# The end of a mixture-of-experts kernel: the last expert's left half matrices in quarters, and the last norm of one token tile closed by TensorE

**Profile.** How to read it: one execution, slowest core, us unless ns; L and a number is a source line. 1 busy time by engine, 2 the same in 40 slices (tenths; PEclk the granted TensorE clock), 3 DMA queues, 4 the chain that set the end, 5 groups by cost and what they waited for, 6 DMA issues and landing times.

```text
span 773.6 us, 12439 instructions
## 1 busy us (share of the span) xinstructions
PE 742.0 (96%) x4408; PEld 453.2 (59%) x4409; DVE 344.2 (44%) x854; ACT 253.9 (33%) x539; POOL 27.8 (4%) x56
## 2 busy tenths in 40 slices
PE   8999999999999999999999999999999998898894
PEld 6978789998889999943333333333333332333331
DVE  7687566545768777674212221223213221211205
ACT  5665534546767555431011101111111101101111
POOL 3032000000001000000000000000000000000000
PEclk9999999999999999999999999999999999999998
DMA  9895414335040865999999999999999999999994
GB/s 281 316 346 218 163 55 154 135 145 218 2 190 29 327 268 233 427 364 427 428 424 430 424 428 424 430 422 432 429 424 429 427 424 430 430 421 431 424 423 170
DMA packets 39075, 251.42 MB, mean 325 GB/s; under 512 B 6177, under 2 KB 13426, under 8 KB 24194
## 3 DMA queue, kind: packets, MB, share of 16 engines
q1 hardware_dynamic: 38896, 250.93, 79.0%
q10 hardware_dynamic: 146, 0.04, 0.0%
HBM read 249.91 MB, written 1.05 MB: 324 GB/s over the span
## 4 chain that ended last, share of the span: by engine, by line
PE 70%; SPq 17%; DMA 6%; DVE 5%; issue 1%; ACT 1%; POOL 0%; DVEq 0%; ACTq 0%; POOLq 0%
PE ps L2262 27%; PE ps L1844 8%; PE ps L1846 8%; PE ps L1845 8%; DMA down_x<-in_w_down_e_dram 5%; SPq L608 3%; SPq L627 3%; PE ps L2210 2%; SPq L593 2%; PE ps L1921 2%; PE ps L2217 1%; PE ps L2198 1%; SPq L605 1%; DVE xc L1224 1%; SPq L590 1%
## 5 line engine op out<-in xcount | busy, mean ns | idle before, releaser
L2262 PE MATMUL ps<-raw,xg 128*64 128x512 f32 x512 | 116.6, 608 | 8.0 <-DMA raw<-in_w_gate_e_dram 5.4
L1844 PE MATMUL ps<-hi_h,whi 128*128 128x272 f32 (+1 forms) x384 | 111.5, 290 | 0.4 <-DVE wlo L1141 0.3
L1846 PE MATMUL ps<-hi_h,wlo 128*128 128x272 f32 (+1 forms) x384 | 109.3, 285 | 0.0
L1845 PE MATMUL ps<-lo_h,whi 128*128 128x272 f32 (+1 forms) x384 | 109.1, 284 | 0.0
L1141 DVE TENSOR_TENSOR wlo<-raw,whi 128x512 fp32r<-128x512 f32 x128 | 82.6, 686 | 38.3 <-ACT whi L769 37.6
L2262 PEld LDWEIGHTS ps<-raw,xg 128*64 128x64 f32 x512 | 37.8, 140 | 84.1 <-issue 75.5
L769 ACT CAST whi<-raw 128x512 fp32r<-128x512 f32 (+1 forms) x128 | 74.1, 618 | 14.5 <-PE ps L1846 12.3
L1844 PEld LDWEIGHTS ps<-hi_h,whi 128*128 128x128 f32 x384 | 72.3, 188 | 4.3 <-issue 2.5
L1846 PEld LDWEIGHTS ps<-hi_h,wlo 128*128 128x128 f32 x384 | 72.4, 188 | 0.0
L1845 PEld LDWEIGHTS ps<-lo_h,whi 128*128 128x128 f32 x384 | 72.3, 188 | 0.0
L2262 PE MATMUL ps<-gate_x,xg 128*64 128x512 f32 x256 | 56.9, 594 | 6.4 <-DMA gate_x<-in_w_gate_e_dram 6.4
(11 more groups left out here) (368 smaller groups left out, 1174.2 us busy)
## 6 DMA issues: line engine op xcount, KB each, us to landing
raw<-in_w_down_e_dram SPq DMA_DIRECT2D x16, 2048.0 KB, 32.2
gate_x<-in_w_gate_e_dram SPq DMA_DIRECT2D x15, 2048.0 KB, 31.3
raw<-in_w_in_dram SPq DMA_DIRECT2D x28, 1024.0 KB, 9.1
raw<-in_w_gate_e_dram SPq DMA_DIRECT2D x14, 2048.0 KB, 35.1
raw<-in_w_up_e_dram SPq DMA_DIRECT2D x14, 2048.0 KB, 36.4
down_x<-in_w_down_e_dram SPq DMA_DIRECT2D x8, 2048.0 KB, 35.8
up_x_right<-in_w_up_e_dram SPq DMA_DIRECT2D x16, 1024.0 KB, 36.4
up_x_left<-in_w_up_e_dram SPq DMA_DIRECT2D x8, 2048.0 KB, 35.6
```

The costliest lines, as they stand in the source:

```text
L1844: mm(o, w1, hi[:, k, c0:c0 + n], start=(k == 0), stop=False)
L1845: mm(o, w1, lo[:, k, c0:c0 + n], start=False, stop=False)
L1846: last = mm(o, w2, hi[:, k, c0:c0 + n], start=False, stop=(k == KB - 1))
L2262: last = mm(ps[r0:r0 + SLOTS, bank_no, :], lhs[:, k % 4, k // 4, :], w[:, k % 2, 512 * c:512 * c + 512], start=(k == 0), stop=(k == KB - 1))
```

**Starting point.**

| what | value |
|---|---|
| median of 3 runs | 775.91 us (775.72 to 776.21) |
| the profiled execution | 775.38 us, span 773.6 us |
| PE busy | 742.0 us (96%) |
| DVE busy | 344.2 us (44%) |
| ACT busy | 253.9 us (33%) |
| GpSimd (POOL) busy | 27.8 us (4%) |
| DMA moved | 251.42 MB, mean 325 GB/s |
| chain that ended last, by engine | PE 70%, SyncE's queue 17%, DMA 6%, DVE 5% |

**Task.**

```python
def layer_norm(x, g, b):
    xf = x.astype(jnp.float32)
    mu = jnp.mean(xf, axis=-1, keepdims=True)
    var = jnp.mean(jnp.square(xf - mu), axis=-1, keepdims=True)
    y = (xf - mu) * lax.rsqrt(var + LN_EPS) * g.astype(jnp.float32) + b.astype(jnp.float32)
    return y.astype(x.dtype)
...
    for e in range(N_EXPERTS):          # 16 experts, group-limited top 2 of them per token
        h = jax.nn.silu(xt @ w_gate[e]) * (xt @ w_up[e])
        y = y + combine[:, e:e + 1] * (h @ w_down[e]).astype(f32)
...
        h = layer_norm(DN_ALPHA * h + ffn, ln2_g[l], ln2_b[l])
    return h[:, LEAD:]
```

**Patch.** The left halves of the last expert's gate, up and down matrices are fetched as two transfers of 1 MB each, into the same places, with a semaphore for each; the last 1 MB of the up matrix is fetched as two transfers of 512 KB, and the last block of the up product waits for the second. TensorE waits for each part at the quarter or block that reads it.

In the last norm, tile 0 is closed by TensorE. VectorE makes (x - mean) * gain, and a diagonal matrix of the reciprocal root; TensorE puts the offset row into two free PSUM banks, with a product whose left operand has ones in its first row alone and which reads the broadcast offset at its full height of 128 rows, and adds diagonal times (x - mean) * gain; ScalarE copies the two banks to SBUF. VectorE takes tile 1's gain in one operation of 1024 columns and then its scale and offset in two of 512. Three small products ("fills", 128 x 128 by 128 columns into a PSUM bank that nothing reads afterwards) run ahead of the last scatter and three more ahead of the closing products. The stores of the two tiles wait for semaphores of their own. The fills are this helper, which is not changed:

```diff
--- before.py
+++ after.py
@@ -269,6 +269,7 @@
                   at("up_x_right1", [P, 2, D], F + 16384))
     z_hi = at("z_hi", [P, 512], F, F32R)
     z_lo = at("z_lo", [P, 512], UNIT + 2048, F32R)
+    tail_diag = at("tail_diag", [P, P], UNIT + 6144)
     slot_weight = nc.alloc_sbuf_tensor_at("slot_weight", [P, 1], F32, offset=stats8_at + 32)
     xg = at("xg", [P, 4, 2, SLOTS], F + 4096)
     pick = at("pick", [P, TT, 2 * SLOTS], F + 6144)
@@ -407,6 +408,9 @@
     s.z_ready = nc.alloc_semaphore("z_ready")
     s.wpick_ready = nc.alloc_semaphore("wpick_ready")
     s.fin_ready = nc.alloc_semaphore("fin_ready")
+    s.fin_ready1 = nc.alloc_semaphore("fin_ready1")
+    s.gained = nc.alloc_semaphore("gained")
+    s.normed = nc.alloc_semaphore("normed")
     raw_in = [[nc.alloc_semaphore(f"raw_in_{a}_{q}") for q in range(4)] for a in range(3)]
     evac = [nc.alloc_semaphore(f"evac_{n}") for n in range(9)]
 
@@ -573,12 +577,22 @@
                 sp.dma_start(flat(raw_quarter(ESLOT[j], q)), flat(expert_rows(w, e, half)[:, 2 * i:2 * i + 2, :])
                              ).then_inc(raw_in[ESLOT[j]][landed], 16)
 
+        def in_quarters(w, e, half, tile, free, used, landed):
+
+            for i, done in enumerate(landed):
+                sp.wait_ge(used, free + i)
+                sp.dma_start(flat(tile[:, 2 * i:2 * i + 2, :]), flat(expert_rows(w, e, half)[:, 2 * i:2 * i + 2, :])
+                             ).then_inc(done, 16)
+
         def fetch_gate(e, odd):
 
             last = last_block(e - 2)
             for half in range(2):
                 if isinstance(e, int) and e == 2:
                     quarters(w_gate, e, half, 0, s.gate_used, last)
+                    continue
+                if isinstance(e, int) and e == NE - 1 and not half:
+                    in_quarters(w_gate, e, 0, gate_x, last * 4 + 1, s.gate_used, (raw_in[ESLOT[1]][2], gate_x_in[0]))
                     continue
                 sp.wait_ge(s.gate_used, last * 4 + (2 * half + 2))
                 if isinstance(e, int) and e == NE - 1 and half:
@@ -600,11 +614,20 @@
                 for half in range(2):
                     quarters(w_up, e, half, 1, s.up_used, last)
                 return
-            sp.wait_ge(s.up_used, last * 4 + 2)
+            final = isinstance(e, int) and e == NE - 1
+            if final:
+                in_quarters(w_up, e, 0, up_x_left, last * 4 + 1, s.up_used, (raw_in[ESLOT[2]][2], up_x_in[0]))
+            else:
+                sp.wait_ge(s.up_used, last * 4 + 2)
             if odd:
-                sp.dma_start(flat(up_x_left[:]), flat(expert_rows(w_up, e, 0))).then_inc(up_x_in[0], 16)
+                if not final:
+                    sp.dma_start(flat(up_x_left[:]), flat(expert_rows(w_up, e, 0))).then_inc(up_x_in[0], 16)
                 for j in range(2):
                     sp.wait_ge(s.up_used, last * 4 + (j + 3))
+                    if final and j:
+                        for i, landed in ((2, up_x_in[2]), (3, raw_in[ESLOT[1]][3])):
+                            sp.dma_start(up_x_right[1][:, i - 2, :], expert_rows(w_up, e, 1)[:, i, :]).then_inc(landed, 16)
+                        continue
                     sp.dma_start(flat(up_x_right[j][:]), flat(expert_rows(w_up, e, 1)[:, 2 * j:2 * j + 2, :])
                                  ).then_inc(up_x_in[1 + j], 16)
             else:
@@ -615,9 +638,14 @@
         def fetch_down(e, odd):
 
             last = last_block(e - 2)
-            sp.wait_ge(s.down_used, last * 4 + 2)
+            final = isinstance(e, int) and e == NE - 1
+            if final:
+                in_quarters(w_down, e, 0, down_x, last * 4 + 1, s.down_used, (raw_in[ESLOT[2]][3], down_x_in))
+            else:
+                sp.wait_ge(s.down_used, last * 4 + 2)
             if odd:
-                sp.dma_start(flat(down_x[:]), flat(expert_rows(w_down, e, 0))).then_inc(down_x_in, 16)
+                if not final:
+                    sp.dma_start(flat(down_x[:]), flat(expert_rows(w_down, e, 0))).then_inc(down_x_in, 16)
                 for part in range(2):
                     sp.wait_ge(s.down_used, last * 4 + (part + 3))
                     if isinstance(e, int) and e == NE - 1 and part:
@@ -648,8 +676,8 @@
             sp.dma_start(rows1[:, j, :], v[0].partition_broadcast(P)).then_inc(s.rows_in_in, 16)
         for t in range(TT):
             for c in range(2):
-                sp.wait_ge(s.fin_ready, 2 * t + c + 1)
-                sp.dma_start(out[0, P * t:P * t + P, 512 * c:512 * c + 512], raw[:, ESLOT[0], t, 512 * c:512 * c + 512]
+                sp.wait_ge(s.fin_ready1 if t else s.fin_ready, c + 1)
+                sp.dma_start(out[0, P * t:P * t + P, 512 * c:512 * c + 512], raw[:, ESLOT[0], 1 if t else 2, 512 * c:512 * c + 512]
                              ).then_inc(s.stored, 16)
         sp.wait_ge(s.stored, 16 * 2 * TT)
 
@@ -1071,6 +1099,9 @@
         act.wait_ge(s.tail_sum, 2)
         act.activation(tail_junk[:], tail_x[:], ACT.Square, bias=tail_sums[:, 1:2],
                        accum_out=tail_sums[:, 2:3]).then_inc(s.tail_sum, 1)
+        for c in range(2):
+            act.wait_ge(s.normed, c + 1)
+            act.copy(raw[:, ESLOT[0], 2, 512 * c:512 * c + 512], ps[:, c, :]).then_inc(s.fin_ready, 1)
 
 
     @block.vector
@@ -1782,20 +1813,26 @@
                                      op0=ALU.mult, op1=ALU.subtract).then_inc(s.acc_base, 1)
         variance(0)
         dve.wait_ge(s.rows_in_in, 64)
-        for t in range(TT):
-            if t:
-                dve.wait_ge(s.tail_sum, 2)
-            for c in range(2):
-                cols = slice(512 * c, 512 * c + 512)
-                own(dve.scalar_tensor_tensor(out=raw[:, ESLOT[0], t, cols], in0=tail_x[:, cols] if t else ps[:, B_ACC[c], :],
-                                             scalar=tail_sums[:, 1:2] if t else mv[:, t, 0:1], in1=rows1[:, 0, cols],
-                                             op0=ALU.add if t else ALU.subtract, op1=ALU.mult))
-            dve.wait_ge(s.rstd1, t + 2)
-            own.settle()
-            for c in range(2):
-                cols = slice(512 * c, 512 * c + 512)
-                dve.scalar_tensor_tensor(out=raw[:, ESLOT[0], t, cols], in0=raw[:, ESLOT[0], t, cols], scalar=rstd[:, t:t + 1],
-                                         in1=rows1[:, 1, cols], op0=ALU.mult, op1=ALU.add).then_inc(s.fin_ready, 1)
+
+        def with_gain(c):
+
+            cols = slice(512 * c, 512 * c + 512)
+            return dve.scalar_tensor_tensor(out=raw[:, ESLOT[0], 0, cols], in0=ps[:, B_ACC[c], :], scalar=mv[:, 0, 0:1],
+                                            in1=rows1[:, 0, cols], op0=ALU.subtract, op1=ALU.mult)
+
+        with_gain(0).then_inc(s.gained, 1)
+        dve.wait_ge(s.rstd1, 2)
+        dve.tensor_scalar(tail_diag[:], ident[:], rstd[:, 0:1], None, ALU.mult).then_inc(s.gained, 1)
+        with_gain(1).then_inc(s.gained, 1)
+        dve.wait_ge(s.tail_sum, 2)
+        own(dve.scalar_tensor_tensor(out=raw[:, ESLOT[0], 1, :], in0=tail_x[:], scalar=tail_sums[:, 1:2], in1=rows1[:, 0, :],
+                                     op0=ALU.add, op1=ALU.mult))
+        dve.wait_ge(s.rstd1, 3)
+        own.settle()
+        for c in range(2):
+            cols = slice(512 * c, 512 * c + 512)
+            dve.scalar_tensor_tensor(out=raw[:, ESLOT[0], 1, cols], in0=raw[:, ESLOT[0], 1, cols], scalar=rstd[:, 1:2],
+                                     in1=rows1[:, 1, cols], op0=ALU.mult, op1=ALU.add).then_inc(s.fin_ready1, 1)
 
 
     @block.tensor
@@ -2237,7 +2276,11 @@
                     if j == 0 and q % 2 == 0:
                         pe.wait_ge(s.xg_ready, u * 2 + (half + 1))
                     w = raw[:, ESLOT[j], 2 * q:2 * q + 2, :]
-                    if j == 0 and odd:
+                    if final and q == 0:
+                        pe.wait_ge(*((raw_in[ESLOT[1]][2], 16 * (LAP[1] + 2)), (raw_in[ESLOT[2]][2], 16 * (LAP[2] + 1)),
+                                     (raw_in[ESLOT[2]][3], 16 * (LAP[2] + 1)))[j])
+                        w = (gate_x, up_x_left, down_x)[j][:, 0:2, :]
+                    elif j == 0 and odd:
                         w = gate_x[:, 2 * q:2 * q + 2, :]
                         if isinstance(e, int) and e == NE - 1 and q == 2:
                             pe.wait_ge(raw_in[ESLOT[0]][2], 16 * (LAP[0] + 2))
@@ -2255,6 +2298,8 @@
                         else:
                             pe.wait_ge(raw_in[ESLOT[j]][half], e * 8 + 16 * (LAP[j] + 1))
                     for k in (2 * q, 2 * q + 1):
+                        if final and j == 1 and k == KB - 1:
+                            pe.wait_ge(raw_in[ESLOT[1]][3], 16 * (LAP[1] + 2))
                         if isinstance(e, int) and e == NE - 1 and j == 2 and k == KB - 1:
                             pe.wait_ge(raw_in[ESLOT[0]][3], 16 * (LAP[0] + 2))
                         for c in range(2):
@@ -2308,7 +2353,16 @@
         expert(NE - 1, 1)
```

(9 more changed lines are left out.)

**Forecast.** The last expert's matrix stream, then VectorE in the last norm, were taken to set the end: 775.9 - 1.1 (stream waits) - 1.1 (norm) = 773.7 us, range 772.7 to 774.9.

**Effect.** About level: a run takes 0.19% less time than it did.

The kernel took 774.07 us (median of 16 runs, 773.54 to 775.43) against 775.68 us before (16 runs, 774.94 to 776.21): 1.6 us less, ratio 0.9981 with a 95% interval of 0.9974 to 0.9988. The profiled executions have spans of 772.2 us and 773.6 us.

The account below looks back on a forecast made before the run.

Parts of the forecast that it names:

- the norm was put at 1.1 us: Last norm: about 1.2 us less VectorE work brings the end of tile 1 forward, with 1.1 us taken after handovers.
- At most 1.3 of the 2.65 us of waits for left halves comes back, as the last piece of down still lands when it does: Last expert's stream: same bytes, last piece still lands at 759.4 us; at most 1.3 us returns, 1.1 taken.
- The last piece, with one block of 0.91 us still due after it, sets the product's end: Down product: one 128-row block of 0.91 us remains after 759.4, so it ends at 760.3 us at the earliest.
- Each transfer carries a little more cost, for which 0.2 of the 1.3 us was taken off: Last expert's matrix transfers: each carries a little more cost, so 1.1 us was taken of at most 1.3.
- Tile 0's two closing operations leave VectorE and a small scaling comes, 1.2 us: VectorE in the last norm: loses a 1.41 us pair, gains a 0.24 us scaling, so saves about 1.2 us.
- The end of tile 1, and with it the kernel's, comes as much sooner as VectorE does: Last norm: VectorE's saving of about 1.2 us moves tile 1's end equally, 1.1 us taken after handovers.
- tile 1 still ends last: End of norm: TensorE closes tile 0 about 4.2 us after the scatter; ScalarE's copy precedes VectorE's end by just under 1 us.
- The clock as the way to slower: TensorE's closing: granted clock halves, four products take 7.3 us for 3.6, time 776.9 us; slower by over 0.2%: 0.06.

**Why the prediction was right in direction and size, and where a step failed.**

The kernel became 1.6 us faster (775.68 to 774.07 us) for two reasons that add up. As the left halves come in quarters, TensorE starts its products sooner, and the last down product ends about 1.2 us after the last piece of its matrix has landed where it took 2.2. And the norm ends VectorE's work 1.3 us sooner (8.22 us after the product instead of 9.57), of which 0.7 is lost at the stores: 1.0 + 1.3 - 0.7 = 1.6 us. The forecast was 2.2 us less, at 773.7 us. The time lies inside its range of 772.7 to 774.9, but not because each step held: the norm was put at 1.1 us and brought 0.6, as the loss at the stores was put at nothing, and VectorE's larger gain made up for a part of it.

- **At most 1.3 of the 2.65 us of waits for left halves comes back, as the last piece of down still lands when it does: right as a bound.** It landed at 759.4 us before and 759.6 after, and TensorE now waits 1.6 us for right halves instead of 2.65 for left ones. With only the transfers and their waits changed and the norm as before, the product ended 1.2 us after the last landing; with only the norm changed, 2.1 us after. Forecast 1.1 us; the two traces differ by 0.8 us, and at equal arrival it is 0.9 to 1.0.
- **The last piece, with one block of 0.91 us still due after it, sets the product's end: mis-sized, and an earlier piece set it.** The product ended 1.2 us after that landing. The 0.91 was a block's share of a steady row of them (a quarter of 3.65 us). A block has two pairs of products; a pair follows the one before by 0.43 us, but each product takes 0.59 us, and behind the last pair nothing hides that length. From the last block's first weight load at 759.70 to the product's end at 760.84 it took 1.14 us. What TensorE waited for, by 0.22 us, was the third quarter of down, 1 MB that landed at 757.11; the four blocks from 757.16 then took 3.68 us, with no wait among the products. The last block's first product started at 759.8, some 0.1 us after its weights began to load, so by an estimate from these rows the two pieces put the product's end within about 0.1 us of each other. That the forecast by the last piece came this near was in part luck.
- **Each transfer carries a little more cost, for which 0.2 of the 1.3 us was taken off: not seen, and not ruled out.** With whole left halves the last piece landed at 759.4 and 760.1 us, with quarters at 759.4, 759.6, 759.8 and 760.4. The spread between executions hides any such cost. With only the transfers changed the median fell by 0.5 us where the distances give 0.9 to 1.0, so some tenths stay possible.
- **Tile 0's two closing operations leave VectorE and a small scaling comes, 1.2 us: right, a little under.** VectorE ended 1.3 us sooner after the product, in every kernel with the new norm. The scaling took 0.29 us where 0.24 was put, and one operation of 1024 columns took 1.28 us where tile 1's pair of 512 columns took 1.41.
- **The end of tile 1, and with it the kernel's, comes as much sooner as VectorE does: this step failed.** It took what follows VectorE's last result for a constant. That tile 1 still ends last was right: TensorE closed tile 0 some 4.5 us after the scatter, where 4.2 was forecast. Tile 0's way over TensorE and ScalarE gives its second half at 768.34 us (767.76 + 0.58), 0.7 us ahead of VectorE's last result at 769.06; before, the two pairs of stores had a pause between them. Now tile 1's last store is issued about 0.2 us after its data is ready, since SyncE is still issuing the one ahead of it, and it lands in 2.5 us instead of 2.0, as the DMA engines are still writing the others. The time from VectorE's last result to the end grew from 2.4 to 3.1 us, with only the norm changed as well. With tile 0's two stores left out of the changed kernel it was 2.4 again (one execution). This is the main reason for 1.6 us instead of 2.2.
- **The clock as the way to slower: it did not happen.** The granted clock stayed at 1.00, its level of 2.4 GHz, through the closing products, even with all six fills taken out (one execution).

What the timings alone show is less: the transfers changed alone, 0.9994 of the time before (0.9984 to 1.0004), and the norm changed alone, 0.9995 (0.9985 to 1.0006), are each not told from no change, while both together are (0.9981). The division between the two parts rests on the distances in the traces, one trace of each kernel. How the 0.7 us at the stores divides was read from the two traces (about 0.2 at the issue, 0.5 in the landing) and not tried by itself.

The Trainium skill, "DMA: Bandwidth & Descriptors", section "Issuing engines are not separate DMA queues", says that transfers started by different engines end up on the same 16 DMA engines, and that issuing from several engines saves only sequencer time. The trace agrees so far as the larger share here, 0.5 us, is in the landing; all four stores were issued by SyncE, and a store issued from another engine was not tried.

**What to carry to other kernels.**

When two producers are made to finish close together, look at what they share behind them: a store that used to find the DMA engines idle then waits for its neighbour, so the distance from the last result to the last landing has to be forecast too. A product fed by a stream cannot end sooner than its last piece plus one block that stands by itself (1.14 us here from its first weight load, not the 0.91 of a steady row), so cutting earlier pieces brings at most what lies between that and the present end. Every earlier piece sets such a bound too, its landing plus all blocks still due: here the third quarter of the matrix, with four blocks and 3.68 us behind it, was the one that held. Where a stream's arrival varies by 1 us from execution to execution, read a change of 1 us as a distance from a landing, not as a time from the start.

**What the runs showed of the hardware that was not expected.**

- Smaller transfers shortened SyncE's lead. The last piece of down was issued 31.9 and 32.7 us ahead of its landing in the two traces with whole left halves and 21.5 us in the four with quarters, while the stream moved 427 GB/s in the kernel before and 424 in the changed one between 690 and 730 us; the spread of landings shows no delay. What limits the lead was not tried.
- Stores of 256 KB issued in pairs, 0.7 us apart, landed in 2.0 to 2.1 us from their issue. The Trainium skill, "DMA: Bandwidth & Descriptors", section "Anatomy of one DMA — SWDGE (gpsimd) path", gives for another issuing path a fixed cost of about 2.0 us plus the bytes at 436 GB/s, which would be an estimate of 2.6 us here; the trace of SyncE's stores shows less, and the trace decides.
- The granted clock did not follow idleness at one pace. In the kernel before, TensorE's last product ended near 764, and the clock was still 1.00 in the window from 765 to 766; with only the transfers changed, idle from the same point, it was 0.81 from 764 to 765 and 0.50 from 765 to 766.
